# Modulation matmuls: one column group for each k-tile, four of 512 columns in place of sixteen of 128

### Which function is being tuned?

```python
mod = (silu(c) @ w_ada + b_ada)                  # (9, 2048) @ (2048, 12288)
sh_a, sc_a, g_a, sh_c, sc_c, g_c = split(mod, 6)
h = rmsnorm(x, g) * (1 + sc_a) + sh_a
...                                              # z = h @ w_in, RWKV-7 and mLSTM recurrences, W_out
x = x + g_a * y_mix
h = rmsnorm(x, g2) * (1 + sc_c) + sh_c
x = x + g_c * peer_ffn(h)                        # 16,384 experts, all computed densely
shift, scale = split(silu(c) @ w_ada_final + b_ada_final, 2)
y = rmsnorm(x, g3) * (1 + scale) + shift
```

### Which lines change?

In parts 2 to 7 a step is four matmuls of 512 columns: k-tile i of the tile goes to column group i, so each column group holds the sum over four of the sixteen k-tiles for all 512 columns. The copies take 512 columns in place of 128, and a turn is four matmuls of 9 columns for each quarter in place of one of 36; their 0/1 matrix `fold1` adds the four column groups up. Parts 0 and 1 stay as they were.

```diff
...
@@ -159,6 +159,11 @@
         for r in range(NS):
             fold[32 * g + r, g * NS + r] = 1.0
     put(c1, CST1, "fold", fold)
+    fold1 = np.zeros((P, NS))
+    for g in range(4):
+        for r in range(NS):
+            fold1[32 * g + r, r] = 1.0
+    put(c1, CST1, "fold1", fold1)
     put(c1, CST1, "quad", (i % SM)[:, None] // TS == 4 * np.arange(2)[None, :] + (i // SM)[:, None])
     put(c1, CST1, "seqcol", np.broadcast_to(np.repeat(np.eye(NB), TS, axis=1), (P, NB, SM)))
     return c0, c1
@@ -226,7 +231,7 @@
         ring = [words(M_RING + i * D, D) for i in range(RING_SLOTS)]
         silc = words(M_SILC, KT, 32)
         adas = words(M_ADAS, D)
-        early_row = words(M_AUX + AUX["wg"][0], P)
+        early_row = words(M_AUX + AUX["wg"][0], 4 * P)
         ymix = words(M_YMIX, KT, N)
         hT = words(M_H, KT, N)
 
@@ -808,7 +813,11 @@
                 if j >= 2 + EARLY_PARTS:
                     pe.wait_ge(S("mods_raw"), parts_stored(j - 1))
                 for b in range(4):
-                    mm = matmul(turn_bank(j)[:, b * 4 * NS:(b + 1) * 4 * NS], adas[:, b * P:(b + 1) * P], cst1("fold"))
+                    if j < 2 + EARLY_PARTS:
+                        mm = matmul(turn_bank(j)[:, b * 4 * NS:(b + 1) * 4 * NS], adas[:, b * P:(b + 1) * P], cst1("fold"))
+                        continue
+                    for c in range(4 * b, 4 * b + 4):
+                        mm = matmul(turn_bank(j)[:, c * NS:(c + 1) * NS], adas[:, c * P:(c + 1) * P], cst1("fold1"))
                 mm.then_inc(S("ada_turned"), 1)
 
             def ada_step(j, quarter, q):
@@ -822,6 +831,10 @@
                 n = ada_tile(j, quarter) + q
                 arrived(pe, n)
                 for i in range(4):
+                    if j >= 2 + EARLY_PARTS:
+                        mm = matmul(out[QUAD[i], :], silc[:, 4 * q + i, :], ring[n % RING_SLOTS][:, i * 512:(i + 1) * 512],
+                                    q == 0, q == 3)
+                        continue
                     for g in range(4):
                         mm = matmul(out[32 * g:32 * g + 32, 0:P], silc[:, 4 * q + i, :],
                                     ring[n % RING_SLOTS][:, i * 512 + g * P:i * 512 + (g + 1) * P],
@@ -842,17 +855,17 @@
                 if q == 0:
                     pe.wait_ge(S("ada_copied"), i + 8)
                 for k_ in range(4):
-                    for g in range(4):
-                        mm = matmul(ps[6][32 * g:32 * g + 32, 0:P], silc[:, 4 * q + k_, :],
-                                    early[q % 2][:, k_ * 512 + g * P:k_ * 512 + (g + 1) * P],
-                                    q == k_ == 0, q == k_ == 3)
+                    mm = matmul(ps[6][QUAD[k_], :], silc[:, 4 * q + k_, :], early[q % 2][:, k_ * 512:(k_ + 1) * 512],
+                                q == 0, q == 3)
                 mm.then_inc(S("early_used"), 1)
 
             def early_turn(i):
 
                 pe.wait_ge(S("ada_copied"), i + 9)
-                at = slice(0, 4 * NS) if isinstance(i, int) else bass.ds(i * (4 * NS), 4 * NS)
-                matmul(ps[7][:, at], early_row, cst1("fold")).then_inc(S("ada_turned"), 1)
+                for c in range(4):
+                    at = slice(c * NS, (c + 1) * NS) if isinstance(i, int) else bass.ds(i * (4 * NS) + c * NS, NS)
+                    mm = matmul(ps[7][:, at], early_row[:, c * P:(c + 1) * P], cst1("fold1"))
+                mm.then_inc(S("ada_turned"), 1)
 
             def ada_more(count):
 
@@ -1524,7 +1537,8 @@
             def ada_take(j, quarter):
 
                 act.wait_ge(used, ada_tile(j, quarter) + 4)
-                copy(adas[:, quarter * P:(quarter + 1) * P], ada_bank(j, quarter)[:, 0:P]).then_inc(S("ada_copied"), 1)
+                w = P if j < 2 + EARLY_PARTS else 4 * P
+                copy(adas[:, quarter * w:(quarter + 1) * w], ada_bank(j, quarter)[:, 0:w]).then_inc(S("ada_copied"), 1)
 
             def ada_store(j):
                 act.wait_ge(S("ada_turned"), parts_turned(j))
@@ -1548,7 +1562,7 @@
 
                 act.wait_ge(S("early_used"), i * 4 + 4 * (first + 1))
                 act.wait_ge(S("ada_turned"), i + (first + 5))
-                copy(early_row, ps[6][:, 0:P]).then_inc(S("ada_copied"), 1)
+                copy(early_row, ps[6][:, :]).then_inc(S("ada_copied"), 1)
 
             def hi(n, i=0):
```

More of the change, by code:

```diff
@@ L64 @@
     ("blk", P), ("level", LEVELS * L), ("both", 2 * L), ("eye", L), ("incl", P), ("slevel", 2 * SM), ("sboth", 2 * SM),
-    ("seye", SM), ("sincl", SM), ("seq", NB), ("wreset", N), ("breset", N), ("mreset", N), ("sel", BH * P), ("fold", 4 * NS), ("seqcol", NB * SM), ("comp", 38), ("quad", 2)])
+    ("seye", SM), ("sincl", SM), ("seq", NB), ("wreset", N), ("breset", N), ("mreset", N), ("sel", BH * P), ("fold", 4 * NS), ("seqcol", NB * SM), ("comp", 38), ("quad", 2), ("fold1", NS)])
 PRM, PRM_N = columns([
```

### Where does the old version spend its time?

How to read it: one execution, slowest core, us unless ns; L and a number is a source line. 1 busy time by engine, 2 the same in 40 slices (tenths; PEclk the granted TensorE clock), 3 DMA queues, 4 the chain that set the end, 5 groups by cost and what they waited for, 6 DMA issues and landing times.

```text
span 2814.5 us, 62797 instructions
## 1 busy us (share of the span) xinstructions
PE 2679.5 (95%) x25961; PEld 2579.0 (92%) x25961; DVE 1143.9 (41%) x2316; ACT 961.2 (34%) x1384; POOL 1771.9 (63%) x734
## 2 busy tenths in 40 slices
PE   4899999889879999999999999999999999999997
PEld 3689999668759999999999999999999999999997
DVE  0450255863245548992776131101132111455134
ACT  1333433341123434444333333333333333332333
POOL 0256676023135776886555777777777777888776
PEclk7899999889978999999999999999999999999999
DMA  9977754588655543444554444555445555555443
GB/s 378 335 244 284 269 179 149 189 289 267 201 200 183 178 152 130 155 162 160 185 185 173 167 161 170 190 180 186 166 163 169 190 188 186 185 178 180 163 163 112
DMA packets 150611, 544.93 MB, mean 194 GB/s; under 512 B 9000, under 2 KB 18872, under 8 KB 121656
## 3 DMA queue, kind: packets, MB, share of 16 engines
q1 hardware_dynamic: 137104, 508.59, 51.6%
q10 hardware_dynamic: 11480, 20.44, 1.9%
q0 software_dynamic: 1872, 13.62, 1.2%
HBM read 518.77 MB, written 23.84 MB: 193 GB/s over the span
## 4 chain that ended last, share of the span: by engine, by line
issue 35%; POOL 35%; PE 23%; DMA 3%; DVE 3%; ACT 1%; POOLq 1%; SPq 0%; ACTq 0%; DVEq 0%
POOL ring_lo L700 34%; PE bank L792 23%; DMA kept<-in_w_ada 3%; DVE staged L2004 1%; PE bank L795 0%; DMA staged<-in_w_ada 0%; POOLq L699 0%; DVE staged L2128 0%; POOLq L704 0%; ACT staged L1514 0%; DVE staged L2152 0%; ACT hi_front L1514 0%; DVE staged L1949 0%; POOL staged L785 0%; ACT staged L1511 0%
## 5 line engine op out<-in xcount | busy, mean ns | idle before, releaser
L700 POOL TENSOR_TENSOR ring_lo<-kept,hi_peer 128x1024 fp32r<-128x1024 f32 x544 | 1368.2, 2538 | 469.9 <-ACT hi_peer L1514 469.9
L1514 ACT ACTIVATE hi_peer<-kept 128x1024 fp32r<-128x1024 f32 x544 | 546.4, 1052 | 1142.6 <-PE bank L792 1142.5
L792 PE MATMUL bank<-h_hi,ring_lo 128*128 128x288 f32 x2848 | 840.0, 295 | 0.0
L792 PE MATMUL bank<-h_hi,hi_peer 128*128 128x288 f32 x2048 | 609.8, 298 | 5.2 <-POOL ring_lo L700 2.6
L792 PE MATMUL bank<-act_hi,hi_peer 128*128 128x288 f32 x2048 | 604.5, 295 | 6.7 <-POOL ring_lo L700 3.6
L792 PE MATMUL bank<-h_lo,hi_peer 128*128 128x288 f32 x2048 | 604.9, 295 | 0.0
L792 PE MATMUL bank<-act_hi,ring_lo 128*128 128x288 f32 x2048 | 604.2, 295 | 0.0
L792 PE MATMUL bank<-act_lo,hi_peer 128*128 128x288 f32 x2048 | 603.8, 295 | 0.0
L792 PEld LDWEIGHTS bank<-h_hi,ring_lo 128*128 128x128 f32 x2848 | 539.3, 189 | 0.0
L792 PEld LDWEIGHTS bank<-act_hi,hi_peer 128*128 128x128 f32 x2048 | 384.8, 188 | 8.4 <-POOL ring_lo L700 8.4
L700 POOL TENSOR_TENSOR ring_lo<-kept,hi_front 128x1024 fp32r<-128x1024 f32 x100 | 243.4, 2454 | 236.6 <-ACT hi_front L1514 236.6
(11 more groups left out here) (247 smaller groups left out, 2970.6 us busy)
## 6 DMA issues: line engine op xcount, KB each, us to landing
kept<-in_peer_u SPq DMA_DIRECT2D x128, 1024.0 KB, 4.7
kept<-in_peer_v SPq DMA_DIRECT2D x128, 1024.0 KB, 5.5
kept<-in_w_ada SPq DMA_DIRECT2D x64, 1024.0 KB, 8.8
kept<-in_w_in SPq DMA_DIRECT2D x50, 1024.0 KB, 4.8
staged<-in_w_ada SPq DMA_DIRECT2D x32, 1024.0 KB, 6.4
kept<-in_w_adaf SPq DMA_DIRECT2D x32, 1024.0 KB, 5.5
kept<-in_w_out SPq DMA_DIRECT2D x16, 1024.0 KB, 4.8
kept<-in_w_q SPq DMA_DIRECT2D x16, 1024.0 KB, 4.8
```

Source lines behind the costliest of these rows:

```text
L700: pool.tensor_tensor(ring_lo[:, n % RING_SLOTS, cols], ring[n % RING_SLOTS][:, cols], hi_slot(n)[:, cols].bitcast(F32), ALU.subtract).then ...
L792: return pe.matmul(out, lhsT, rhs, start=start, stop=stop)
L1514: return act.activation(out, in_, ACT.Copy)
```

### What were the times without the change?

| | |
|---|---|
| median of 3 runs | 2816.3 us (2813.85 to 2817.2) |
| the profiled execution: its own time, its span | 2816.32 us, 2814.5 us |
| mean granted clock of TensorE | 0.967 |
| PE busy | 2679.5 us (95%), 25,961 matmul records |
| PEld (weight loads) busy | 2579.0 us (92%), 25,961 records |
| POOL / DVE / ACT busy | 1771.9 / 1143.9 / 961.2 us |
| DMA | 544.93 MB, mean 194 GB/s |

### Faster or slower?

The edit hardly moved the run time (+0.31%).

The changed kernel takes 2825.2 us (median of 15 runs, 2818.62 to 2829.92), the kernel before 2815.5 us (15 runs): a ratio of 1.0031 with a 95% interval of 1.002 to 1.0041. It is slower by 9.7 us, where faster was forecast. The profiled execution after has a span of 2826.8 us against 2814.5.

A forecast was written before the change was run, and what follows sets the result against it. The prediction took TensorE as the bound where the change acts: 2816 us, less 14 for stalls, plus 9 for turns, with stream and copies at 0, gives 2811 us, range 2800 to 2823.

The forecast's parts named there:

- The stream of a step hardly changes: TensorE, steps: 8 records of 512 columns hold it as long as 32 of 128; 0, within 0.08 us a step.
- The row that was read as three steps: Profile row of TensorE before the change, taken as three steps in 2.76 us, 0.92 us each.
- Fewer instructions win back half of the 28.1 us of stalls: TensorE, 420 to 900 us: 64 unrolled steps lose 1,536 records and as many weight loads, so late instructions cost less; -14 us.
- The turns have 144 more records, at 0.06 to 0.07 us each +9 us: Turns on TensorE: 4 x 24 + 8 x 6 more records, each loading 128x128 weights for 9 columns; +9 us.
- The row of 36-column turns: Profile row before the change: 32 records of 36 columns, busy 4.3 us, at most 0.13 us each.
- The copies, four times as wide, were counted at nothing: Copies on ScalarE, which waits more than it works: no cost counted.
- The way to the other side: Stalls stay, set by the fetch; turns cost 0.13 us a record: 2835 us, softened to about 2826; slower had chance 0.21.

### Why was the prediction wrong?

The main cause of the slower kernel is the turns, which the change makes four matmuls of 9 columns in place of one of 36, each with its own load of 128x128 weights. Put alone into the kernel before, they cost 27 us (2842.5 against 2815.4 us); beside the wide steps, with the data unmoved, they cost 25.4 us (2824.3 us, and 2798.9 us with the turns of before). The wide steps (four matmuls of 512 columns) with the turns of before gain 16.5 us (2798.9 against 2815.4 us). The change joins the two and adds a move of the data, and ends at 2825.2 us, +9.7.

- The stream of a step hardly changes: right. A step of 8 records of 512 columns takes 1.00 us and one of 32 records of 128 took 1.01 us. The row that was read as three steps held one step and 64 records of another matmul of the same form; its 0.92 us was a little low, but before and after differ by 0.01 us only, so nothing followed from it.
- Fewer instructions win back half of the 28.1 us of stalls (idle time of TensorE for which the profile shows no releaser), 14 us: the sign and the size of the whole were right, the way only in part. With wide steps and the old turns the stalls fell to 17.2 us, by 10.9, and about as much came from the clock: the stage of the recurrences spent 65 us at half clock (1.2 GHz) in place of 85. So that the gain came out near 14 us is in part luck. That instructions arrive late stays an inference; what the profile shows is a wait with no releaser that shrinks with their number. The Trainium skill (Runtime: NRT & Kernel Launch, "Instruction fetch mechanics") says that instructions are streamed in blocks of 16 KiB by a DMA queue, a cost mostly hidden; the instruction queue's 123 packets for 2.02 MB, and 110 for 1.80 MB after, agree with the block. Whether the stalls are a part of it that is not hidden, no run here shows.
- The turns have 144 more records, at 0.06 to 0.07 us each +9 us: this is the step that failed. The turns measured +27 us alone. The row of 36-column turns gave 0.13 us a record as a bound, and the prediction took half of it and gave no reason. The records are not cheaper: an early turn (inside the dense products of z) went from 0.14 us with 2 records to 0.81 us with 8, so 0.11 us for each more, and a late one (in the recurrences) takes 3.74 us for 32 at clock 1.00, 0.12 us each, with TensorE's weight loads busy for 3.65 us of it. As many records with 128 columns in three of four came to 0.11 us for each more as well. So a record with 128 columns of weights takes about as long whether 9 or 128 columns follow: that is 16 us for 144, nearly twice the 9. The Trainium skill (TensorE: Matmul & The Clock Gate, "LDWEIGHTS (loading the stationary operand)") gives the load of P columns as P / 1.2 ns, by estimate 107 ns for 128 columns. The distance from record to record agrees with it; a single load of the late turn lasts 186 to 192 ns in the trace, as loads overlap.
- What no term of the sum held: the clock. With the narrow turns alone in the kernel before, the granted clock fell to the lower level during the second late turn and the 64 small records behind it (0.76 over 7.18 us, where the kernel before had 1.00 over 2.92 us), so the work behind the turn ran slower too. In the changed kernel it was 0.70 over the third late turn and the 192 small records behind it, which took 11.28 us in place of 5.46 us at 1.00. With as many records that stream 128 columns the clock stayed at 1.00, the first of these stretches took 5.63 us in place of 7.18, and the kernel took 2831.6 us, 12.5 more than the 2819.1 us of the kernel before beside it, in place of 27. So of the turns' cost the records take a half to two thirds, and the clock the rest.
- Nor the constants: nine new columns moved the other tensors by 32 bytes, and the dense products of z, which were not edited, went from 131.7 to 133.4 ns each, about 5 us over z. The move alone shows the same 133.4 ns and 2823.6 against 2815.4 us (ratio 1.0009 to 1.0032); taken back in the changed kernel, 131.7 ns. The time of that last one, 2824.3 us, is too spread to show 5 us.
- The copies, four times as wide, were counted at nothing: right as far as the runs show, since the kernel that had them with the old turns was the faster one.
- The way to the other side was named (stalls stay, turns at the full 0.13 us, 2835 us, softened to about 2826 us) and its time was close by luck: the stalls did fall, and turns cost more than it allowed.

The sum by the measured parts is 2815.4 + 27 - 16.5 = 2826 us without the move, and 2824.3 us was measured for that. With the move, which alone cost 8.2 us, the sum would be 2834 us, and 2825.2 us was measured: in the time of the changed kernel the move does not show, and the runs leave open why.

### What carries over to other kernels?

Count the weight loads of small matmuls, not only their columns: here folding sixteen matmuls of a step into four gained 16.5 us, and the fold behind them, with four times as many full weights, cost 25 to 27 us. Where matmuls of few columns stand between other work on TensorE, read the granted clock of the stretch and not only its busy time. A new constant that moves the tensors behind it can change the time of matmuls that nobody edited (131.7 to 133.4 ns here), so look first for a pattern that is already there and holds the same numbers; in the changed kernel itself that brought no gain in time that the runs could show.

### What did the hardware show that was not expected?

- A busy TensorE can lose its clock: over a turn of 32 records with 9 columns and the 64 small records behind it TensorE was busy for all of 7.18 us, and the granted clock still went from 1.00 to the lower level (0.76 on the mean); with 128 columns in three of four records of the turn the same work took 5.63 us and the clock stayed at 1.00.
- Dense products with the same instructions at the same granted clock took 131.7, 132.8 and 133.4 ns a matmul as their operands lay at the old place, 64 bytes or 32 bytes behind it (one profile for the 64 bytes). Why, and which places are good, the runs leave open; the busy times of the other engines were the same within 1 us in all three stretches.
